# First output projection of a two-block kernel: fp32 products replaced by three products of rounded parts

**Profile.** The page is one execution under the profiler, slowest core; times in us unless marked ns, Lnnn a source line. Parts: engine busy times, 40 slices in busy tenths (PEclk is TensorE's granted clock), DMA queues, the critical chain, the costliest instruction groups (busy, mean ns, idle before and its releaser), DMA issues.

```text
span 1607.1 us, 16314 instructions
## 1 busy us (share of the span) xinstructions
PE 1394.8 (87%) x5950; PEld 935.5 (58%) x5950; DVE 1048.3 (65%) x1860; ACT 587.4 (37%) x908; POOL 516.5 (32%) x554
## 2 busy tenths in 40 slices
PE   8999967876876678777777779999999999999998
PEld 7965666322332223222233337888888898688887
DVE  4646679555656556655646567677898466679873
ACT  4553221221111111111112316874665356456652
POOL 4000046666666666666667750000000000000000
PEclk9999998988988988987788899999999999999999
DMA  9532379899999999999999995424565464355642
GB/s 301 189 105 92 111 299 400 313 353 370 361 383 358 361 366 361 371 373 374 355 367 378 365 349 198 158 105 157 160 207 185 157 210 158 105 179 188 208 166 99
DMA packets 162751, 413.69 MB, mean 257 GB/s; under 512 B 11249, under 2 KB 57579, under 8 KB 162544
## 3 DMA queue, kind: packets, MB, share of 16 engines
q0 software_dynamic: 75664, 272.63, 45.0%
q1 hardware_dynamic: 86832, 139.94, 25.6%
q10 hardware_dynamic: 176, 0.07, 0.0%
HBM read 411.56 MB, written 1.05 MB: 257 GB/s over the span
## 4 chain that ended last, share of the span: by engine, by line
PE 66%; issue 12%; POOL 6%; DMA 5%; DVE 4%; another core or an unknown queue 3%; ACT 3%; DVEq 0%; SPq 0%; ACTq 0%
PE ps L1352 19%; PE ps L1516 9%; PE ps L1536 7%; PE ps L854 7%; PE ps L1524 5%; POOL arena L3294 3%; DMA ring<-in_peer_v,routes 2%; PE ps L1211 1%; PE ps L1507 1%; PE ps L1255 1%; PE ps L1239 1%; POOL ring L3305 1%; PE ps L1269 1%; PE ps L1279 1%
## 5 line engine op out<-in xcount | busy, mean ns | idle before, releaser
L2823 DVE SCALAR_TENSOR_TENSOR arena<-arena,ps 128x1024 f32<-128x1024 f32 x256 | 306.2, 1219 | 197.7 <-DMA arena<-in_peer_u,routes 155.4
L3294 POOL DMA_INDIRECT arena<-in_peer_u,routes x256 | 247.4, 966 | 116.7 <-issue 73.7
L2054 ACT ACTIVATE state<-cst,gatew 128x128 f32<-128x128 f32 x236 | 86.0, 396 | 476.2 <-remote 206.1
L1352 PE MATMUL ps<-ring,state 128*128 128x512 f32 x308 | 167.5, 676 | 80.0 <-issue 70.4
L2386 DVE TENSOR_TENSOR w_lo<-ring,w_hi 128x2048 fp32r<-128x2048 f32 x66 | 151.0, 2290 | 71.8 <-ACT w_hi L2201 71.8
L1352 PEld LDWEIGHTS ps<-ring,state 128*128 128x128 f32 x308 | 60.4, 210 | 177.5 <-issue 177.0
L1516 PE MATMUL ps<-x_both,w_hi 128*128 128x512 f32 x640 | 160.3, 393 | 0.0
L2201 ACT ACTIVATE w_hi<-ring 128x2048 fp32r<-128x2048 f32 x66 | 125.9, 1911 | 68.2 <-PE ps L1536 49.8
L1352 PE MATMUL ps<-mixed,state 128*128 128x512 f32 x156 | 95.7, 759 | 41.5 <-issue 30.9
L1516 PEld LDWEIGHTS ps<-x_both,w_hi 128*128 128x128 f32 x640 | 115.2, 189 | 20.5
L1352 PE MATMUL ps<-wX,state 128*128 128x512 f32 x156 | 81.6, 665 | 26.5 <-issue 24.9
(11 more groups left out here) (547 smaller groups left out, 2516.9 us busy)
## 6 DMA issues: line engine op xcount, KB each, us to landing
ring<-in_ffn_w_up SPq DMA_DIRECT2D x22, 2048.0 KB
ring<-in_ffn_w_down SPq DMA_DIRECT2D x10, 2048.0 KB
ring<-in_even_w_in SPq DMA_DIRECT2D x7, 2048.0 KB
ring<-in_w_in SPq DMA_DIRECT2D x6, 2048.0 KB
ring<-in_odd_w_in SPq DMA_DIRECT2D x6, 2048.0 KB
ring<-in_peer_wq SPq DMA_DIRECT2D x3, 2048.0 KB
ring<-in_w_out SPq DMA_DIRECT2D x2, 2048.0 KB
arena<-in_peer_u,routes POOLq DMA_INDIRECT x256
```

The costliest lines, as they stand in the source:

```text
L1352: last = mm(ps[:, 4 + 2 * (u // PAIR_UNITS) + half_, :], diags[n % DIAGS], v_slots[value_slot(u, b)][:, 512 * half_:512 * half_ + 512], st ...
L2054: do(diags[n % DIAGS], ident, ACT.Copy, scale=gatew[:, u * UROWS + b:u * UROWS + b + 1]).then_inc(diag_ready, 1)
L2823: v.scalar_tensor_tensor(row, row, 1.0, token_tile(u // PAIR_UNITS), ALU.mult, ALU.mult, accum_out=dots[:, b:b + 1]).then_inc(u_used, 1)
L3294: pool.indirect_dma_start(arena[:, b % GATHER_SLOTS, :], None, a["peer_u"][0], route_of(u, b))\
```

**Starting point.**

| what | value |
|---|---|
| median of 3 runs | 1531.95 us (1530.49 to 1537.11) |
| span of the profiled execution | 1607.1 us |
| mean granted TensorE clock in it | 0.940 |
| busy: TensorE matmul, weight load | 1394.8 us (87%), 935.5 us (58%) |
| busy: VectorE, ScalarE, GpSimd | 1048.3 us (65%), 587.4 us (37%), 516.5 us (32%) |
| moved by gathers (software queue) | 272.63 MB |
| moved by loads (q1) | 139.94 MB |
| busy tenths of the DMA engines in 40 slices of 40.2 us | 9532379899999999999999995424565464355642 |
| TensorE busy tenths in the same slices | 8999967876876678777777779999999999999998 |

**Task.**

```python
def first_block(x, ...):            # SEQ = 256 tokens, D_MODEL = 1024, float32
    for i in range(DEPTH):          # DEPTH = 1
        a = rmsnorm(h, mix_norm[i])
        proj = a @ w_in[i]
        ...
        o_hg = hgrn2_mixer(...)     # 512 columns
        o_nsa = nsa_mixer(...)      # 512 columns, 8 heads
        mixed = jnp.concatenate([o_hg, o_nsa], axis=-1).astype(h.dtype)
        h = h + mixed @ w_out[i]    # 256x1024 @ 1024x1024: the product that is changed
        h = h + peer_ffn(rmsnorm(h, ffn_norm[i]), peer_wq[i], peer_keys[i], peer_u[i], peer_v[i])
        gate = jax.nn.sigmoid(rmsnorm(h, ple_gate_norm[i]) @ ple_gate_w[i])
        h = h + (p[i] @ ple_proj[i]) * gate
    return h

def token_block(xt):                # inside peer_ffn, 128 tokens each
    q = (xt @ wq)...                # queries, then scores against sub_keys, top 16 twice
    act = jax.nn.gelu(jnp.einsum('thkd,td->thk', u[expert], xt))
    return jnp.einsum('thkd,thk->td', v[expert], w * act)   # 8 heads x 16 experts a token
```

**Change tried.** Both tiles' products with `w_out` are now made of three fp32r products: high by high, high rows by low weights, low rows by high weights. ScalarE writes the rounded high parts of the weights (`out_cast`), VectorE the low parts (`out_split`). The rows' high parts take the place of the transposed rows; their low parts come from VectorE for tile 0 (`out_lows`) and, for tile 1, from GpSimd, out of a copy that ScalarE makes. In tile 1 the two chunks are interleaved, with the low rows last for both. The scores of one attention step move ahead of tile 0's first product. The first gathers and the first row norm also wait for the end of the projection, since their buffers overlap those of the parts.

```diff
+        OUT_HOME = ((hi_arena[:, 0, :], hi_arena[:, 1, :]), (hi_arena[:, 2, :], hi_arena[:, 7, :]),
+                    (hi_arena[:, 3, :], hi_arena[:, 6, :]), (hi_proj[:, 1024:2048], hn_hi[:, 0:1024]))
+        out_x_lo = [grid(hi_mixed[:, 0:1024], KD, P), grid(hi_arena[:, 4, :], KD, P)]
+        out_x_copy = grid(block(4), KD, P)
...
-            def tile_out(tt, steps=()):
+            def out_part(tt, c, step, steps=()):
...
-                for c in range(2):
+                if step == 0:
                     begin(i1 + c)
-                    for k in range(KD):
-                        if c == 0:
-                            tile_ready("out1", tt, k)
-                        last = mm(ps[:, 2 + c, :], xT[:, k, at], product_slot(i1 + c)[:, k, :], start=(k == 0), stop=(k == KD - 1))
-                        if k == KD - 1:
-                            last.then_inc(chunk_done if tt else wo_done, 1)
-                        if (c, k) in steps:
-                            attention_step(steps[c, k])
+                if step == 2:
+                    pe.wait_ge(in_lo, out_lo_count(f"tile {tt}"))
+                for k in range(KD):
+                    w_, lo_, hi_ = out_weights(c, k // 4, k % 4 // 2)
+                    if c == step == 0:
+                        tile_ready("out1", tt, k)
+                        if tt == k == 0:
+                            pe.wait_ge(in_lo, out_lo_count("tile 0, first half"))
+                    if step == 0 and k % 4 == 0:
+                        pe.wait_ge(in_hi, out_hi_count(c, k // 4))
+                    if step == 1 and k % 4 == 0:
+                        pe.wait_ge(in_lo, out_lo_count((c, k // 4)))
+                    x_ = out_x_lo[tt][:, k, :] if step == 2 else m_hi[:, k, at]
+                    last = mm(ps[:, 2 + c, :], x_, (lo_ if step == 1 else hi_)[:, k % 2, :],
+                              start=(step == k == 0), stop=(step == 2 and k == KD - 1))
+                    if step == 2 and k == KD - 1:
+                        last.then_inc(chunk_done if tt else wo_done, 1)
+                    if (tt, c, step, k) == (0, 0, 0, 3):
+                        weights_turned(NH)
+                    if (c, KD * step + k) in steps:
+                        attention_step(steps[c, KD * step + k])
...
             tile_turn("out1", 0)
-            tile_out(0, {(c, k): NH + 2 + 4 * c + k // 2 for c in range(2) for k in (1, 3, 5, 7)})
+            scores(NH + 2)
+            for c in range(2):
+                for step in range(3):
+                    out_part(0, c, step, {(c_, at): NH + 3 + 4 * c_ + n for c_ in range(2) for n, at in enumerate((7, 12, 17, 23)) if (c_, n) != (1, 3)})
...
             tile_turn("out1", 1)
-            tile_out(1)
+            for c, step in ((0, 0), (0, 1), (1, 0), (1, 1), (0, 2), (1, 2)):
+                out_part(1, c, step)
...
+            def out_cast(c, half_):
+
+                act.wait_ge(*loaded(CHUNK_AT["w_out"] + c))
+                for pair_ in range(2):
+                    w, _, hi = out_weights(c, half_, pair_)
+                    last = do(hi, w, ACT.Copy)
+                last.then_inc(in_hi, 1)
+
+            def out_copied():
+
+                bank, g = TILE_BANK["out1", 1], TURN_GAIN["out1"]
+                for k in range(KD):
+                    last = do(out_x_copy[:, k, :], ps[:, bank + k // 4, k % 4 * P:(k % 4 + 1) * P], ACT.Copy, scale=gcol[:, g + k:g + k + 1])
+                last.then_inc(in_hi, 1)
...
             keys_to_tokens(0, 1, 5)
+            for half_ in range(2):
+                out_cast(0, half_)
...
                 exps(i)
+                if i in (NH + 1, NH + 2):
+                    out_cast(1, i - NH - 1)
...
             tile_turn("out1", 1, (0, 1))
+            out_copied()
...
+            def out_lows():
+
+                n, bank, g = TILE_TURNS.index(("out1", 0)), TILE_BANK["out1", 0], TURN_GAIN["out1"]
+                for k in range(KD):
+                    if k % 4 == 0:
+                        dve.wait_ge((xT_low, xT_high)[k // 4], n + 1)
+                    ins = v.scalar_tensor_tensor(out_x_lo[0][:, k, :], ps[:, bank + k // 4, k % 4 * P:(k % 4 + 1) * P], gcol[:, g + k:g + k + 1],
+                                                 m_hi[:, k, 0:P].bitcast(F32), ALU.mult, ALU.subtract)
+                    if k % 4 == 3:
+                        ins.then_inc(in_lo, 1)
+
+            def out_split(c, half_):
+
+                dve.wait_ge(in_hi, out_hi_count(c, half_))
+                for pair_ in range(2):
+                    w, lo, hi = out_weights(c, half_, pair_)
+                    ins = v.tensor_tensor(lo, w, hi.bitcast(F32), ALU.subtract)
+                ins.then_inc(in_lo, 1)
...
             hg_mixed(0)
+            for half_ in range(2):
+                out_split(0, half_)
             shift(NH)
             tile_turn("out1", 0)
+            out_lows()
             hg_copied(1)
...
             for u in range(NH + 2, NH + 5):
                 shift(u)
+                if u > NH + 2:
+                    out_split(1, u - NH - 3)
...
             route(0)
+            dve.wait_ge(chunk_done, CHUNK_AT["w_out"] + 2)
             row_norm(0)
...
+            pool.wait_ge(in_hi, OUT_COPIED)
+            pool.tensor_tensor(out_x_lo[1], out_x_copy, m_hi[:, :, P:T].bitcast(F32), ALU.subtract).then_inc(in_lo, 1)
...
             pool.wait_ge(idx_ready, 1)
+            pool.wait_ge(chunk_done, CHUNK_AT["w_out"] + 2)
             for b in range(UROWS):
                 gather_u(0, b)
```

More of the change, by code:

```diff
@@ L590, in two_blocks, with out_hi_count, out_lo_count, out_weights @@
         in_x_lo = [hi_mixed[:, 0:512], hi_mixed[:, 1024:1536], state_hi[:, 2048:2560], hn_hi[:, 512:1024]]
+        OUT_SPLITS = ((0, 0), (0, 1), (1, 0), (1, 1))
+        OUT_HOME = ((hi_arena[:, 0, :], hi_arena[:, 1, :]), (hi_arena[:, 2, :], hi_arena[:, 7, :]),
+                    (hi_arena[:, 3, :], hi_arena[:, 6, :]), (hi_proj[:, 1024:2048], hn_hi[:, 0:1024]))
+        OUT_LOWS = ((0, 0), (0, 1), "tile 0, first half", "tile 0", (1, 0), (1, 1), "tile 1")
+        out_x_lo = [grid(hi_mixed[:, 0:1024], KD, P), grid(hi_arena[:, 4, :], KD, P)]
+        out_x_copy = grid(block(4), KD, P)
+        def out_hi_count(c, half_):
+            return len(IN_ORDER) + OUT_SPLITS.index((c, half_)) + 2
+        def out_lo_count(of):
+            return len(IN_ORDER) + OUT_LOWS.index(of) + 2
+        OUT_COPIED = len(IN_ORDER) + len(OUT_SPLITS) + 2
+        def out_weights(c, half_, pair_):
+            rows_ = slice(4 * half_ + 2 * pair_, 4 * half_ + 2 * pair_ + 2)
+            w, lo = (slot(CHUNK_AT["w_out"] + c, t)[:, 0:4096].rearrange("p (k n) -> p k n", k=KD)[:, rows_, :] for t in (ring, lo_ring))
+            return w, lo, OUT_HOME[OUT_SPLITS.index((c, half_))][pair_].rearrange("p (k n) -> p k n", k=2)
         def in_row(of, k):
@@ L1895, in tile_square @@
                 at = slice(512 * c, 512 * c + 512)
-                ins = do((hn[:, 1, :] if tt else block(6))[:, at], h[:, tt, at], ACT.Square, scale=D ** -0.5, accum_out=ss[:, NORMS.index(f"peer{tt}"), c, tt:tt + 1])
+                ins = do((hn[:, 1, :] if tt else block(5))[:, at], h[:, tt, at], ACT.Square, scale=D ** -0.5, accum_out=ss[:, NORMS.index(f"peer{tt}"), c, tt:tt + 1])
                 if c == 1:
@@ L1906, in tile_turn @@
                         col = G_ONE if g is None else g + k
-                        last = do(xT[:, k, tt * P:(tt + 1) * P], ps[:, bank + half_, k % 4 * P:(k % 4 + 1) * P], ACT.Copy,
-                                  scale=gcol[:, col:col + 1])
+                        last = do((m_hi if name == "out1" else xT)[:, k, tt * P:(tt + 1) * P], ps[:, bank + half_, k % 4 * P:(k % 4 + 1) * P],
+                                  ACT.Copy, scale=gcol[:, col:col + 1])
                     last.then_inc((xT_low, xT_high)[half_], 1)
+            def out_cast(c, half_):
[9 more added lines that the diff above has]
+                last.then_inc(in_hi, 1)
             def weights_copied(u):
@@ L2304, in tile_turn @@
                     col = G_ONE if g is None else g + k
-                    ins = v.tensor_scalar(xT[:, k, tt * P:(tt + 1) * P], ps[:, bank, k * P:(k + 1) * P], gcol[:, col:col + 1], None, ALU.mult)
+                    ins = v.tensor_scalar((m_hi if name == "out1" else xT)[:, k, tt * P:(tt + 1) * P], ps[:, bank, k * P:(k + 1) * P],
+                                          gcol[:, col:col + 1], None, ALU.mult)
                 ins.then_inc(xT_low, 1)
+            def out_lows():
[13 more added lines that the diff above has]
+                ins.then_inc(in_lo, 1)
             def tile_residual(tt, *chunks):
```

**Effect.** The edit hardly moved the run time (+0.46%).

The changed kernel takes 1536.25 us (median of 6 runs, 1535.86 to 1543.88), the kernel before took 1531.26 us beside it (6 runs, 1530.49 to 1537.11). The ratio is 1.0046, with a 95% interval of 1.0032 to 1.0059: slower by 5.0 us at the medians.

The account below looks back on a forecast made before the run. TensorE was taken to set the pace at the change, with tile 1's gain meeting the query-weight load: 2 us later release, less 1.5 for tile 0, plus 0.5 to 1 contention, summed as +1 us to 1533 us, range 1528 to 1538.5.

Parts of the forecast that it names:

- The late release of the weight slot: Tile 1's projection: chunk 0 finishes after 40 of 48 products, 9.2 us instead of 7.1, 2 us later, delaying the query-weight load.
- the credit set against it: Tile 0's projection: 1.5 us net gained, so tile 1's query-weight load starts only 0.5 us later.
- the wait for the low rows: Tile 0's start: first subtractions and low parts hold its first product back about 2 us, early scores hiding 1.
- most falls into gaps of those engines: ScalarE and VectorE: added weight casts and subtractions, 7.6 and 9.2 us, fall mostly into those engines' gaps.
- a projection of 11 us: Each tile's projection on TensorE: three products of 0.23 us replace one of 0.86, so about 13.8 us falls to 11.
- Contention: Tile 1's query-weight load: the next load and first gathers now run beside it, for perhaps 0.5 to 1 us.
- The rival: Tile 0's routes and gathers, freed 3 to 4 us earlier, set the gather stretch's start: 1528.5 us; no separate chance given.

**Why the prediction was right in direction and short in size.**

The forecast was 1533 us, 1 us slower than before, in a range of 1528 to 1538.5; the measured time is 1536.25 us, 5.0 us slower. The late release of the weight slot was foreseen. But the largest term, the clock, was not in the sum, and a credit in it was not earned; that the time still falls into the range is owed to the width of the range.

**Where the time went.** The main cause is tile 1's projection, and it has two parts. Its products now come in six steps, with the two weight chunks interleaved, and the first chunk is finished late: 9.45 us after the projection's start instead of 7.12. The load of the query weights waits for that chunk's slot, so it is issued 2.3 us later; with the first chunk done after 32 products instead of 40 the excess fell from 5.0 to 3.2 us. And since the projection as a whole is shorter while its first chunk is done later, TensorE waits idle for that load for 6.6 us instead of 1.2. The granted clock falls to 0.50, the lower level of 1.2 GHz, and the queries of tile 1 start there: 9.1 to 10.4 us instead of 7.4. With products of no use put into that idle time the excess fell from 5.0 to 2.1 us; with both, to 0.4 us, within noise. With tile 1 alone put back to fp32 the kernel took 1530.80 us, against 1530.61 for the kernel before; with tile 0 alone put back, 1535.69.

The delay can be followed to the gathers. VectorE's first run of 14 products with gathered rows behind the choice of tile 1's keys starts at 224.06 us with tile 1 put back. It starts at 228.31 with all of the change and only tile 0's holes filled, at 226.60 with the first chunk done after 32 products, and at 226.21 with the idle time filled: 4.2, 2.5 and 2.2 us later. The excess of the three times over that of the kernel with tile 1 put back is 4.6, 3.0 and 1.9 us. The pieces of the four chains, in this order:

```profile
224.06 8.08 DVE arena L2924 x14
...
228.31 8.08 DVE arena L2912 x14
...
226.60 8.08 DVE arena L2908 x14
...
226.21 8.08 DVE arena L2909 x14
```

**The late release** was forecast: 2 us later from 40 products of 0.23 us against 7.1 us. The trace says 2.3 us. This step was right.

**The step that failed** is the credit set against it: "less the 1.5 us of tile 0, the load starts 0.5 us later". Tile 0 gave 0. The kernel with tile 0's new form and the old tile 1 starts tile 1's projection at 186.81, before did at 186.76. The saving turned into holes, as the stretches of tile 0 show: first the kernel before, then the changed kernel with only tile 1's idle time filled, whose clock stayed at 1.00 (busy us of TensorE stands behind the length).

```profile
138.00:148.00 10.00, 8.41 (x38) 4.95 (x39) 7.29 (x14) 6.63 (x19) 0.00 (x0) 1.00 0.90 315
148.00:158.00 10.00, 10.00 (x47) 6.14 (x47) 3.86 (x6) 4.60 (x15) 0.00 (x0) 1.00 0.00 0
158.00:174.00 16.00, 15.97 (x92) 11.12 (x91) 4.56 (x9) 7.30 (x20) 0.00 (x0) 1.00 0.18 67
```
```profile
138.00:148.00 10.00, 6.47 (x32) 4.23 (x32) 9.79 (x23) 6.61 (x16) 0.00 (x0) 1.00 0.90 316
148.00:158.00 10.00, 9.58 (x56) 7.58 (x56) 6.01 (x7) 6.89 (x18) 0.00 (x0) 1.00 0.00 0
158.00:174.00 16.00, 15.81 (x102) 13.09 (x101) 6.34 (x12) 8.02 (x23) 0.00 (x0) 1.00 0.19 67
```

TensorE works 31.9 us of the 36 instead of 34.4: 2.5 us less work in the same time. These rows of the second kernel's timeline name the two main holes, of 1.27 and 1.69 us:

```profile
142.06 1.17 PE L1288 MATMUL ps<-hi_arena,m_hi 128*128 128x512 f32 x4 [1.27 <-DVE hi_mixed L2376]
...
145.90 1.99 ACT L1957 ACTIVATE hi_arena<-ring 128x1024 fp32r<-128x1024 f32 x2
...
147.80 0.57 ACT L1971 ACTIVATE proj<-ps 128x512 f32<-128x512 f32 x1
...
148.42 1.11 PE L1123 MATMUL ps<-proj 128*128 128x64 f32 x8 [1.69 <-ACT proj L1971]
```

The first, the wait for the low rows, was in the forecast, at 1 us net; the first product came 1.46 us later (142.06 against 140.60). The second was not: "most falls into gaps of those engines" had counted ScalarE's free time and not its order. The cast of the second chunk's first half stands ahead of the copy that TensorE's next step waits for, and holds it from about 146.7 until 147.80. The values behind it start at 148.37 to 148.42 also where the low clock had made TensorE late (tile 1 put back, hole of 0.57 us) and where the hole was filled. That these holes use up the saving is read from the traces; no run moved the cast.

**The step that was missing** is the clock, 2.8 to 2.9 us by the times of the two pairs of kernels. The forecast's own numbers had the idle time in them: a projection of 11 us whose first chunk is done at 9.2 leaves 1.8 us of an 8 us load covered, 6.2 us idle. It took the wait as a delay and went no further. The Trainium skill, "TensorE: Matmul & The Clock Gate", in the section "Loop structure matters more than you think", lists just such a wait for a DMA, of 8 us, as one that drops the clock to half. The trace agrees: 0.52 granted from 209 to 213 us behind an idle time of 6.66 us.

**Contention** was put at 0.5 to 1 us on the load, with the next load and the gathers beside it. It takes 8.2 to 8.4 us instead of 8.0: 0.2 to 0.4 us, an oversized term.

**The rival**, that tile 0's routes and gathers come 3 to 4 us earlier and set the start of the gather stretch (1528.5 us), had no ground: tile 0 gained nothing, and its routes (the row numbers that the gathers wait for) even came 1.2 us later, at 202.11 us with the idle time filled against 200.95 us with tile 1 put back. The rows show why. While GpSimd makes tile 1's low rows, a small cast of VectorE takes 1.29 us instead of 0.18, and ends when GpSimd does. First the kernel with the idle time filled, then the one with tile 1 put back:

```profile
189.88 2.39 POOL L3373 TENSOR_TENSOR hi_arena<-arena,m_hi 128x1024 fp32r<-128x1024 f32 x1 [4.07 <-ACT arena L1964]
191.01 1.29 DVE L2872 CAST k2tok<-k2tok 128x32 f32<-128x32 uint32 x1
```
```profile
190.97 0.18 DVE L2887 CAST k2tok<-k2tok 128x32 f32<-128x32 uint32 x1
```

This cost was not in the forecast. With the release and the clock mended it is still there, so it is at most a part of the 0.4 us that is left.

**The sum.** Summed again with the measured terms: 2.3 for the release, 0.3 for the load, 2.0 to 2.9 for the clock, 0 for tile 0, is 4.6 to 5.5 us; measured 5.0.

Not settled: the times give 2.8 to 2.9 us for the clock, while the queries are 1.7 to 2.9 us longer in the four profiled executions that have the idle time. And the last 0.4 us above before may be noise or the late routes of tile 0.

**What to carry to other kernels.**

A faster product ahead of a load that waits for the last reader of its slot gains nothing if the slot is released later; here tile 1's projection ended 2.7 us earlier (198.04 against 200.73) and the release came 2.3 us later. Order the steps so that the chunk whose slot is wanted is done first, and check the release, not the end of the group. When work ahead of a fixed wait gets shorter, ask how long the engine will now sit idle and at which clock the next group will start: here it cost more by the clock (2.8 to 2.9 us) than by the delay itself (1.7 to 1.8). And when casts are put on an engine with much free time, look at which copy stands behind them in its order.

**What the runs showed of the hardware.**

TensorE's idle time before the queries and the clock behind it: 1.2 to 1.3 us idle, clock 1.00, 7.41 us; 4.68 us idle, 0.50 from 202 to 206 us, 9.85 us; 6.57 to 6.68 us idle, 9.10 to 10.35 us. With the same 6.6 us filled but for 0.51 us: 1.00 and 7.41 us.

Short holes did it too, and not in every execution. The code of tile 0 is the same in the changed kernel, in the one with chunk 0 done after 32 products, in the one with the idle time filled and in the one with both edits. Between 138 and 149 us TensorE has holes of 1.3 us at most in the second and fourth, and one of 1.7 us besides in the first and third. In the changed kernel the clock stays at 1.00 until 148 us and is at 0.50 until 158. With the other order it falls between 142 and 144 us and is back at 1.00 by 148. With the idle time filled it stays at 1.00 throughout. With both edits it is at 0.50 from 144 to 166 us, though TensorE is busy all of that time; that execution is 8.4 us above its kernel's median. In the profile of before, with one hole of 1.59 us, the clock stayed at 1.00.

A small VectorE instruction beside GpSimd's subtraction of 128x1024 (2.39 us) took 1.29 us instead of 0.18: the cast of 128x32 above. It is the same in the changed kernel (195.59 to 196.88 us, with the subtraction from 194.45 to 196.84).
